# Small matmuls reordered so that consecutive ones lie in different 32-column quarters of the array: a one-layer mixed kernel on one core

### Which function is being tuned?

```python
pa, pb, pc, pd = split(rmsnorm(x) @ w_in)
ya = rwkv7_mixer(pa, shift, s0, ...)       # 4 heads of 64; state by sequence
yb = fox(pb, k_pool, v_pool, page_table)   # attention with forget gates; sampled rows: 256 gathered past rows
yc = sgu(pc, ...)                          # masked 128 x 128 mixing per head
yd = dilated(pd, k_buf, v_buf)             # attention; sampled rows: 256 past rows
x = x + merge_groups(ya, yb, yc, yd) @ w_out
x = x + cross_attend(rmsnorm(x), wq, wo, mk, mv)   # 4 heads of 256; each sampled sequence has its own 256 x 1024 mk, mv
x = x + peer_ffn(rmsnorm(x), wq, keys, u_tab, v_tab)  # 8 heads x 16 experts per row, rows gathered by index
y = rmsnorm(x)
```

### What does the change do?

Every stage named above gets another order of the same calls. `heads()` takes `par` as the inner loop. Where several calls stood together for one head, sequence or chunk, the loop over them is now the outer one and the loop over halves or quarters the inner one. In `scross_k` the sequences 0, 2, 4, 6 come first, interleaved, then 1, 3, 5, 7, each after all four have landed; the signals are now two, `("k", 0)` and `("k", 1)`, and `scross_v` signals `("v", 0)` and `("v", 1)` after four sequences each. SyncE loads in the same order, and the value loads wait for the half that frees their place. Two waits of other engines take the new names (lines 1363 and 1827 before). Some `start` flags change, since a `start` clears a whole bank of its quarter. No call is added or removed.

```diff
@@ -430,8 +430,8 @@
     def heads():
-        for par in range(2):
-            for c in range(2):
+        for c in range(2):
+            for par in range(2):
...
     def tile_mats(t):
@@ -544,10 +544,11 @@
...
             load_block(b)
-        for i in range(2 * B):
-            if i >= B:
-                sp.wait_ge(*at("pe_mr", ("k", i - B)))
-            sp.dma_start(MR[:, i % B, :], io["mk_s" if i < B else "mv_s"][i % B]).then_inc(S.sem(f"mr{i % B}_in"), 16)
+        for b in (0, 2, 4, 6, 1, 3, 5, 7):
+            sp.dma_start(MR[:, b, :], io["mk_s"][b]).then_inc(S.sem(f"mr{b}_in"), 16)
+        for b in (0, 2, 1, 3, 4, 6, 5, 7):
+            sp.wait_ge(*at("pe_mr", ("k", b % 2)))
+            sp.dma_start(MR[:, b, :], io["mv_s"][b]).then_inc(S.sem(f"mr{b}_in"), 16)
@@ -767,11 +768,10 @@
...
             pe.wait_ge(*at("act_rw", ("u0n", t)))
-            for i, par, c, h, ph in heads():
-                mm(PS[ph, 4, c * m:(c + 1) * m], TOK[0:m, 3, hs(h)], a4t(i), start=True, stop=False,
-                   skip_group_check=True)
-                ins = mm(PS[ph, 4, c * m:(c + 1) * m], U0n[0:m, hs(h)], a3t(i), start=False, stop=True,
-                         skip_group_check=True)
+            for first in (True, False):
+                for i, par, c, h, ph in heads():
+                    ins = mm(PS[ph, 4, c * m:(c + 1) * m], (TOK[0:m, 3, hs(h)] if first else U0n[0:m, hs(h)]),
+                             a4t(i) if first else a3t(i), start=first and c == 0, stop=not first, skip_group_check=True)
@@ -780,9 +780,11 @@
...
                     mm(PS[ph, bank, c * HD:(c + 1) * HD], WA[rows, 0, hs(h)], TOK[rows, 1, hs(h)],
-                       start=True, stop=True, skip_group_check=True)
+                       start=c == 0, stop=True, skip_group_check=True)
+                for i, par, c, h, ph in heads():
                     mm(PS[ph, bank, P + c * HD:P + (c + 1) * HD], TOK[rows, 2, hs(h)], TOK[rows, 3, hs(h)],
-                       start=True, stop=False, skip_group_check=True)
+                       start=False, stop=False, skip_group_check=True)
+                for i, par, c, h, ph in heads():
@@ -807,13 +809,15 @@
...
                 pe.wait_ge(*at("pool_rw", ("x", c)))
-                for par in range(2):
-                    h, ph, fs = 2 * c + par, slice(HD * par, HD * par + HD), slice(HD * par, HD * par + HD)
-                    mm(PS[ph, 2 + c, :], WA[0:TS, 0, hs(h)], XB[:, :, fs], start=True, stop=True,
+                pair = [(2 * c + par, slice(HD * par, HD * par + HD)) for par in range(2)]
+                for h, ph in pair:
+                    mm(PS[ph, 2 + c, :], WA[0:TS, 0, hs(h)], XB[:, :, ph], start=True, stop=True,
                        skip_group_check=True)
-                    mm(PS[ph, 6 + c, :], TOK[0:TS, 2, hs(h)], XV[:, :, fs], start=True, stop=False,
+                for h, ph in pair:
+                    mm(PS[ph, 6 + c, :], TOK[0:TS, 2, hs(h)], XV[:, :, ph], start=True, stop=False,
                        skip_group_check=True)
-                    ins = mm(PS[ph, 6 + c, :], TOK[0:TS, 1, hs(h)], XU[:, :, fs], start=False, stop=True,
+                for h, ph in pair:
+                    ins = mm(PS[ph, 6 + c, :], TOK[0:TS, 1, hs(h)], XU[:, :, ph], start=False, stop=True,
@@ -829,13 +833,13 @@
         def rw_out():
             pe.wait_ge(*at("dve_rw", ("smn", 1)))
-            for i, par, c, h, ph in heads():
-                for n in range(8):
+            for n in range(8):
+                for i, par, c, h, ph in heads():
...
             ins.then_inc(*inc("pe_rw", "yst"))
-            for i, par, c, h, ph in heads():
-                for b in range(B):
+            for b in range(B):
+                for i, par, c, h, ph in heads():
@@ -919,12 +923,14 @@
...
                     pe.wait_ge(S.sem("dk_in"), 16)
-                for b in range(B):
-                    rows = slice(32 * (b // 2), 32 * (b // 2) + 32)
-                    for c in range(2):
+                for odd, c in ((0, 0), (0, 1), (1, 0), (1, 1)):
+                    for j in range(4):
+                        b, rows = 2 * j + odd, slice(32 * j, 32 * j + 32)
                         k = KTB[:, b, :, c, :] if g == 0 else KTD[:, b, c, :]
-                        mm(ps[rows, 0:PAST], QB[:, g, b, c, :], k, start=g == 1 and b % 2 == 0 and c == 0,
+                        mm(ps[rows, 0:PAST], QB[:, g, b, c, :], k, start=g == 1 and odd == 0 and c == 0,
                            stop=False, skip_group_check=True)
+                    for j in range(4):
+                        b, rows = 2 * j + odd, slice(32 * j, 32 * j + 32)
@@ -939,13 +945,16 @@
...
                 v = VB if g == 0 else VD
-                for b in range(B):
-                    pair, rows = slice(b // 2 * 32, b // 2 * 32 + 32), slice(32 * (b % 4), 32 * (b % 4) + 32)
-                    o = PS[rows, 6 + g, b // 4 * GW:(b // 4 + 1) * GW]
-                    for kt in range(2):
-                        mm(o, PTs[:, g, kt, pair], v[:, b, kt, :], start=kt == 0, stop=False, skip_group_check=True)
-                    ins = mm(o, PTs[0:TS, g, 2, pair], hTok[0:TS, 2, vc:vc + GW], start=False, stop=True,
-                             skip_group_check=True)
+                for j in range(2):
+                    for kt in range(3):
+                        for q in range(4):
+                            b, rows = 4 * j + q, slice(32 * q, 32 * q + 32)
+                            pair, o = slice(b // 2 * 32, b // 2 * 32 + 32), PS[rows, 6 + g, j * GW:(j + 1) * GW]
+                            if kt < 2:
+                                mm(o, PTs[:, g, kt, pair], v[:, b, kt, :], start=kt == 0, stop=False, skip_group_check=True)
+                            else:
+                                ins = mm(o, PTs[0:TS, g, 2, pair], hTok[0:TS, 2, vc:vc + GW], start=False, stop=True,
+                                         skip_group_check=True)
@@ -1022,13 +1031,15 @@
...
             pe.wait_ge(*at("act_lin", ("unit", LAST[27])))
-            for b in range(B):
-                rows = slice(32 * (b // 2), 32 * (b // 2) + 32)
-                pe.wait_ge(S.sem(f"mr{b}_in"), 16)
+            for odd in range(2):
+                for j in range(4):
+                    pe.wait_ge(S.sem(f"mr{2 * j + odd}_in"), 16)
                 for c in range(KC):
-                    ins = mm(PS[rows, 0, 0:MEM], QX[:, b, c, :], MR[:, b, c * MEM:(c + 1) * MEM],
-                             start=b % 2 == 0 and c == 0, stop=b % 2 == 1 and c == KC - 1, skip_group_check=True)
-                ins.then_inc(*inc("pe_mr", ("k", b)))
+                    for j in range(4):
+                        b, rows = 2 * j + odd, slice(32 * j, 32 * j + 32)
+                        ins = mm(PS[rows, 0, 0:MEM], QX[:, b, c, :], MR[:, b, c * MEM:(c + 1) * MEM],
+                                 start=odd == 0 and c == 0, stop=odd == 1 and c == KC - 1, skip_group_check=True)
+                ins.then_inc(*inc("pe_mr", ("k", odd)))
         def scross_v():
@@ -1038,15 +1049,15 @@
...
             pe.wait_ge(*at("act_cx", "pts"))
-            for b in range(B):
-                pair, rows = slice(b // 2 * 32, b // 2 * 32 + 32), slice(32 * (b % 4), 32 * (b % 4) + 32)
-                pe.wait_ge(S.sem(f"mr{b}_in"), 16 * 2)
-                for half in range(2):
-                    for kt in range(2):
-                        a = kt * D + half * 512
-                        ins = mm(PS[rows, 2 + 2 * (b // 4) + half, :], PTy[:, kt, pair], MR[:, b, a:a + 512],
+            for j in range(2):
+                for b in range(4 * j, 4 * j + 4):
+                    pe.wait_ge(S.sem(f"mr{b}_in"), 16 * 2)
+                for half, kt in ((0, 0), (0, 1), (1, 0), (1, 1)):
+                    for q in range(4):
+                        b, rows, a = 4 * j + q, slice(32 * q, 32 * q + 32), kt * D + half * 512
+                        ins = mm(PS[rows, 2 + 2 * j + half, :], PTy[:, kt, b // 2 * 32:b // 2 * 32 + 32], MR[:, b, a:a + 512],
                                  start=kt == 0, stop=kt == 1, skip_group_check=True)
-                ins.then_inc(*inc("pe_mr", ("v", b)))
+                ins.then_inc(*inc("pe_mr", ("v", j)))
@@ -1360,7 +1371,7 @@
...
             for j in range(2):
-                act.wait_ge(*at("pe_mr", ("v", 4 * j + 3)))
+                act.wait_ge(*at("pe_mr", ("v", j)))
@@ -1824,7 +1835,7 @@
...
         def scross_k():
-            dve.wait_ge(*at("pe_mr", ("k", B - 1)))
+            dve.wait_ge(*at("pe_mr", ("k", 1)))
```

### What does the profiler show before the change?

One profiled execution on the slowest core, in us unless ns is written; L12 is line 12 of the kernel. 1 busy time (PEld: TensorE's weight loads), 2 busy tenths in 40 slices (PEclk: granted clock), 3 DMA queues, 4 the chain that ended last, 5 costly groups with the idle time before them and its releaser, 6 DMA issues.

```text
span 1373.3 us, 12844 instructions
## 1 busy us (share of the span) xinstructions
PE 1180.6 (86%) x4406; PEld 640.5 (47%) x4406; DVE 659.7 (48%) x1685; ACT 446.7 (33%) x1249; POOL 378.4 (28%) x382
## 2 busy tenths in 40 slices
PE   6999999796998899977999998787887777778776
PEld 5777878564246655755544443232232222222211
DVE  2353212554021103135756676667667666766554
ACT  2231210341010202022444444444444444443443
POOL 0500021540000000002534445544444344344340
PEclk9999996898669999999999999999999999999999
DMA  8431131742007584318999999999999999999995
GB/s 290 124 93 31 35 112 52 282 131 70 0 24 248 193 313 138 123 62 337 357 389 427 426 419 427 427 427 426 426 427 426 427 426 426 427 427 427 425 427 226
DMA packets 96642, 387.99 MB, mean 283 GB/s; under 512 B 8320, under 2 KB 53312, under 8 KB 57152
## 3 DMA queue, kind: packets, MB, share of 16 engines
q0 software_dynamic: 43520, 306.24, 53.6%
q1 hardware_dynamic: 50752, 78.83, 16.7%
q10 hardware_dynamic: 2304, 2.10, 0.4%
HBM read 381.19 MB, written 5.42 MB: 282 GB/s over the span
## 4 chain that ended last, share of the span: by engine, by line
PE 57%; DMA 27%; ACT 8%; DVE 5%; issue 2%; POOL 1%; ACTq 0%; SPq 0%; POOLq 0%; DVEq 0%
DMA near<-peer_uv,idx 18%; PE ps L1095 15%; PE ps L605 14%; DMA far<-peer_uv,idx 8%; PE ps L613 8%; PE ps L946 2%; PE ps L1029 2%; PE ps L713 1%; ACT L1378 1%; ACT L1389 1%; PE ps L1047 1%; PE ps L947 1%; ACT dg L1398 1%; DVE near L1942 1%; PE ps L926 1%
## 5 line engine op out<-in xcount | busy, mean ns | idle before, releaser
L1095 PE MATMUL ps<-near,dg 128*128 128x512 f32 (+1 forms) x852 | 418.0, 621 | 79.3 <-ACT dg L1398 79.0
L2032 POOL DMA_INDIRECT near<-peer_uv,idx x213 | 230.0, 1080 | 428.6 <-PE ps L1095 287.3
L1942 DVE CUSTOM_DVE_ANT_0 near<-near,XN 128x1024 f32<-128x1024 f32 x192 | 235.2, 1225 | 150.6 <-DMA near<-peer_uv,idx 149.9
L1095 PEld LDWEIGHTS ps<-near,dg 128*128 128x128 f32 (+1 forms) x852 | 149.4, 186 | 311.5 <-ACT dg L1398 177.6
L1095 PE MATMUL ps<-far,dg 128*128 128x512 f32 (+1 forms) x300 | 149.2, 628 | 43.0 <-ACT dg L1398 43.0
L605 PE MATMUL ps<-xT,W 128*128 128x288 f32 x672 | 181.0, 413 | 0.9 <-DVE xT L1441 0.5
L1389 ACT ACTIVATE gl<-act 128x1 f32<-128x1 f32 x288 | 58.0, 201 | 335.6 <-DVE act L1942 335.3
L605 PEld LDWEIGHTS ps<-xT,W 128*128 128x128 f32 x672 | 128.3, 193 | 62.3 <-issue 33.9
L1398 ACT ACTIVATE dg<-const,wv 128x128 f32<-128x128 f32 (+1 forms) x288 | 113.0, 393 | 13.6 <-PE ps L1095 4.3
L1095 PEld LDWEIGHTS ps<-far,dg 128*128 128x128 f32 (+1 forms) x300 | 49.7, 182 | 141.9 <-ACT dg L1398 95.2
L2032 POOL DMA_INDIRECT far<-peer_uv,idx x75 | 79.1, 1055 | 108.6 <-PE ps L1095 100.5
(11 more groups left out here) (393 smaller groups left out, 1314.2 us busy)
## 6 DMA issues: line engine op xcount, KB each, us to landing
W<-w_in SPq DMA_DIRECT2D x11, 1024.0 KB, 5.4
MR<-mk_s SPq DMA_DIRECT2D x8, 1024.0 KB, 13.9
MR<-mv_s SPq DMA_DIRECT2D x8, 1024.0 KB, 4.9
W<-peer_wq SPq DMA_DIRECT2D x8, 1024.0 KB, 6.0
W<-ca_wk SPq DMA_DIRECT2D x4, 1024.0 KB, 5.8
W<-ca_wv SPq DMA_DIRECT2D x4, 1024.0 KB, 5.8
W<-w_out SPq DMA_DIRECT2D x4, 1024.0 KB, 6.6
W<-ca_wq SPq DMA_DIRECT2D x4, 1024.0 KB, 5.1
```

The costliest lines, as they stand in the source:

```text
L1095: ins = mm(PS[0:m, 2 + 2 * t + half, :], dg[:, n % DGS, 0:m], row(n)[:, D + half * 512:D + (half + 1) * 512], start=False, stop=False, ski ...
L1942: V.tensor_tensor_reduce(out=u, in0=u, in1=x, scale=1.0, scalar=0.0, op0=ALU.mult, op1=ALU.add, accum_out=M["act"][:, par, k:k + 1]).then_ ...
L2032: G.indirect_dma_start(row(n), None, io["peer_uv"], bass.IndirectOffsetOnAxis(ap=M["idx3"][:, it % 3, k:k + 1], axis=0))\
```

### How fast was the old version?

| | us |
|---|---|
| time of the profiled execution | 1375.11 |
| its span (first to last instruction) | 1373.3 |
| runs shown: median (lowest, highest) of 3 | 1375.72 (1363.77, 1376.14) |
| TensorE, VectorE, ScalarE, GpSimd busy | 1180.6, 659.7, 446.7, 378.4 |
| granted TensorE clock, mean share | 0.94 |

### Did it help?

The edit saved 5.9% of the run time.

The changed kernel takes 1293.95 us (median of 4 runs, 1287.33 to 1299.01), the kernel before 1375.93 beside it: a ratio of 0.941, with an interval of 0.933 to 0.949. The forecast was 1294.0. The profiled execution of the changed kernel took 1299.01 us (span 1297.2), 76.1 less than the profiled one of before.

What follows compares the result with a forecast made beforehand. TensorE (57% of the last chain) was taken to bound the time before a gather of fixed length, 750 us. Terms summing to 81.4 us took 1375.1 to 1293.7, so 1294; range 1283 to 1300, with run spread 1278 to 1318.

Steps and rivals of the forecast that it cites:

- (a): V products of the sampled attention, lines 946 and 947: one period serves four batches, 45.4 us becomes 9.0, saving 36.4.
- (b): Keys of the sampled cross attention, line 1029: 32 groups of four, 7.2 us instead of 25.3, saving 18.1.
- (c): Values of the sampled cross attention, line 1047: 16 groups, 7.0 us instead of 15.85, saving 8.8.
- (d): Keys of the sampled attention, lines 926 and 928: eight steps, 6.8 us instead of 14.8, saving 8.0.
- (e): Products with the states, lines 834 and 839: 64 pairs in 6.7 us instead of 13 us, saving 6.0.
- (f): Sample's matrices, lines 812 to 816: a set of twelve takes 2.8 us instead of 3.63, two sets saving 1.7.
- (g): The tiles' lines 771 to 786: VectorE idles less between chunks, two tiles saving 2.4 us, bounds 0 and 4.
- (h): SyncE's key and value loads for the cross attention: about 1 us of cover, cost 0; without it 0 to 8 us.
- rival 3: Cross attention values: their loads come late and stall 4 to 8 us, time 1298 to 1302 us; chance 0.08.
- Rival 1: TensorE's weight loads go one after another and set the pace, 29 us more, time 1323 us; chance 0.05.
- Rivals 2: Reordered TensorE products run two at a time and not four, 36 us more, time 1330 us; chance 0.06.
- rival 5: Every change of quarter drains TensorE's array, 0.11 us at some 400 calls, and overlap is lost: 1430 us; chance 0.03.

### Why was the prediction right, and where it was only lucky?

The forecast four quarters at a time, loads in time (0.75) is what happened. By its terms, in the two profiled executions:

| term | predicted | measured | from, to |
|---|---|---|---|
| (a) V products | 36.4 | 38.8 | 45.17, 6.32 |
| (b) cross keys | 18.1 | 18.2 | 25.3, 7.1 |
| (c) cross values | 8.8 | 8.8 | 15.85, 7.07 |
| (d) sampled keys | 8.0 | 8.1 | 14.8, 6.7 |
| (e) state products | 6.0 | 5.6 | 12.6, 7.0 |
| (f) sample's matrices | 1.7 | 1.4 | twice 3.63, 2.72 and 3.19 |
| (g) tiles | 2.4 | 3.7 | line 799 3.1 us earlier, first tile 0.6 later |
| (h) loads | 0 | 0 | no stall |

Their sum is 84.6, and the 44 dense products beside (f) gave 2.3 more (6.6 to 5.0 us for each 22, at the full clock, less the 0.86 for GpSimd). The first gather came only 79.9 us earlier. Of the 7.0 between, the tiles began 0.6 us later, and dense stages stood at half clock in this execution where they did not before: 32 MATMULs of w_out 7.74 to 8.93 us, the 128 of ca_wq 31.3 to 32.9, line 1076 (1065 before) 3.70 to 5.53, and 2.9 ahead of the sampled attention, 7.5 in all; about 1 us came back in smaller pieces. With the gather 3.8 longer, 76.1 are left. So the profiled pair missed the sum of 81.4 by 5, and the medians met it (1375.93 - 1293.95 = 82.0). That is in part luck: beside the experiments the kernel before had medians of 1373.72 and 1364.98 us (seven runs each), and against the second the change is worth 71 us.

- The step that fell short is the ground of (a): "the stage comes after idle time as before, so it starts low". It started at 1.00, and 6.3 us lie at the low end of the bounds 5.7 to 11.4. Behind it is a larger thing that the prediction took for granted: 45.4 us as the price of the old order. It is the price at half clock; at the full one it is 24.5. The order by itself is worth 18 us, the other 21 only against executions where the clock falls. The sum came out because the profile that it was read from has this stage at half clock, as have the two taken later. The spread of the runs shown, 1363.8 to 1376.1, was a sign that I put into the range and did not look into.
- In (b) to (f) the pace read from line 609 was the right one: 128 MATMULs in 7.11 us against 7.2 worked out. The 0.417 us for a single one was a mean over stretches at both clocks (one lasts 0.38 to 0.40 in the changed kernel), which hardly shows in the pace, 0.216 for 0.218.
- In (f) I called the second set's wait for GpSimd hidden. It is hidden when the dense products in front run partly at half clock; at full clock 0.86 us of it showed. The set behind it then took 3.19 us and not 2.72, since its last four MATMULs ran into half clock (1.49 us for 1.02).
- (g) was sized low, 2.4 for 3.7, inside its bounds of 0 and 4; the 3.7 is read from one pair of executions.
- In (h) the cover was 2 us and not 1, and rival 3 (loads too late) didn't come about.
- Rival 1 (loads one after another): 16 loads of line 954 are busy 0.59 us within 1.07 of matmuls, and line 1040 took 7.11 us where this rival needs 14.1. That is the rule of the Trainium skill (TensorE: Matmul & The Clock Gate, The mechanism), by which a load overlaps only where the row group differs; the trace does not agree.
- Rivals 2 (two at a time), 4 (no effect) and 5 (a drain at every change of quarter) are refuted by the same rows. A price of the kind that rival 5 feared exists, but at a change of the row count (0.13 us).

### What carries over to other kernels?

In this kernel (float32, left operands of 32 columns) small products whose outputs lie in different 32-column quarters ran four side by side where a quarter got four MATMULs on end or fewer, about two side by side at eight, and did not overlap across a change of the row count. So sort by form first, then rotate the quarters. A stage that stands at half clock in one profile may not do so in the next execution: before its price goes into a sum, look whether the runs of the same kernel spread by as much, and work the term out at both clocks.

### What was not expected of the hardware?

- One program ran the same 98 MATMULs in 45.3 us at a granted clock of 0.50 and in 24.6 at 1.00, in two executions. It was at half in five of the six profiles with both orders of the sampled attention old, and in none of the eight with at least one of them new. Each of those eight kernels was profiled once, and why is open.
- Runs of four MATMULs in a quarter cost nothing against single turns (3.5 us for 64), while runs of eight cost more than twice as much (8.2).
- A change between 128 and 32 rows cost 0.13 us at the full clock (a group with two changes fewer took 2.86 us for 3.13), and no batch started beside the one ahead of such a change (1.53 us each, one after another).
